# Every second weight unit, from the attention's output projection on, loaded by GpSimd through its own queue

## The chip, the cores and the metric

One Trainium2 chip. The program runs once on all 8 cores; the time is the device time of the slowest core, in microseconds.

## The reference

One inference step of a one-layer decoder trunk in float32: 512 prompt tokens and 8 sequences of 4 sample tokens, model width 2048, hidden width 8192, 256 memory tokens, 4 attention heads of 512.

```python
h = rms(x); u, bg, cg, v = split(h @ w_in)          # 4 x 1024 columns
x = x + concat([pool_mixer(u), bg * conv3(cg * v)]) @ w_out
q = rms(x) @ w_q;  k, v = rms(mem) @ w_k, rms(mem) @ w_v    # the prompt's; the sample's come from a cache
x = x + (softmax(q @ k.T / sqrt(512)) @ v) @ w_o
x = x + square(relu(rms(x) @ w_up)) @ w_down
y = rms(x)
```

Outputs are y for both groups of tokens, the new states of the pooling and the convolution, and the prompt's memory keys and values.

## The kernel before

**Tiling.** Each core takes 64 prompt rows and one sample sequence of 4, so T = 68 tokens, and every core reads all weights: 240 units of [128 partitions x 2048] float32, 1 MB each. The stages in order are mix (units 0 to 31), out (32 to 47), two slices of the keys and values (48 to 51), q (52 to 67), k (68 to 81), v (82 to 95), o (96 to 111), up (112 to 175) and down (176 to 239). o is the attention's output projection.

**A unit's way.** SyncE loads it into a slot of a ring (`raw`). ScalarE rounds each half of 1024 columns to float32r into `high` (line 694), DVE writes the difference raw - high over the raw unit as `low` (line 734), and TensorE multiplies: tokens' high part by high, tokens' low part by high, tokens' high part by low, 12 matmuls of 512 columns for a unit of o, up or down (line 1088). Its last matmul raises `units_used`. ScalarE, DVE and TensorE take the units strictly in their order; folds, norms, the softmax and other side work are placed between units by a written-out plan.

**Slots.** `RING = 8` slots serve all units. With unit 96 two further slots (`more_raw`, 8 and 9) come into use, free once block 1 of v (units 84 to 87) is used, and with unit 104 another two (10 and 11), free once v is done. `slots()` gives every unit its slot, the count of loads that the slot has then had (for the wait on its semaphore) and the unit that held the slot before. There is one semaphore per slot, `raw_loaded[slot]`.

**Who issues what.** All weight loads are issued by SyncE in order (lines 504, 506 and 512), each after a wait for `units_used` to pass the unit that had the slot before. How far loads run ahead of the products is set in the program by that wait alone. After the loads SyncE stores y in four pieces (line 516), each after its piece of the last norm. GpSimd issues small loads and stores of the states, stores the keys and values (line 536), waits for the scores (`scored`, 4) and loads the sample's cached values, 2 MB (line 538); its last instructions are waits for its stores.

Of the kernel before, what the change touches and what calls it, by code (L numbers as in the profile page):

```python
# [45 lines left out]
HD = HT * P  # L46
# [4 lines left out]
SLICE = D // CORES  # L51
# [3 lines left out]
RING = 8  # L55
# [22 lines left out]
def plan():  # L78

    first, last, units = {}, {}, 0  # L80
    for stage, blocks, whole in STAGES:
        for b in range(blocks):
            count = whole - 1 if stage == "k" and key_block(b)[0] == 0 else whole // 2 if (stage, b) == ("v", 0) else whole
            first[stage, b], last[stage, b] = units, units + count - 1
            units += count
    return first, last, units


FIRST, LAST, SPLITS = plan()
# [7 lines left out]
def own_rows(b):  # L97

    stage, j = b
    n = LAST[b] - FIRST[b] + 1  # L100
    if stage == "v_slice" or b == ("v", 0):
        return [(OWN_AT["v"] + 2 * i, OWN_AT["v"] + 2 * i + 1) for i in range(n)]
    if stage == "k":
        return [(OWN_AT["k"] + 2 * j + 2 - n + i,) for i in range(n)]
    return [(OWN_AT[stage] + {"q": 8, "v": 4, "o": 8}.get(stage, 0) * j + i,) for i in range(n)]


OWN_ROWS = {FIRST[b] + i: rows for b in FIRST if b[0] in OWN_STAGES for i, rows in enumerate(own_rows(b))}
SHARED_SPLITS = [n for n in range(SPLITS) if n not in OWN_SPLITS]
# [16 lines left out]
EXTRA = 2  # L126
EXTRA_FROM = [(FIRST["o", 0] + LAG["extra_0"], LAST["v", 1]), (FIRST["o", 0] + LAG["extra_1"], LAST["v", 3])]


def slots():  # L130

    free, out, held, loads = list(range(RING)), [], {}, {}
    for n in range(SPLITS):
        for i, (start, _) in enumerate(EXTRA_FROM):
            if n == start:
                free = [RING + EXTRA * i + e for e in range(EXTRA)] + free
        slot = free.pop(0)
        free.append(slot)
        held.setdefault(slot, []).append(n)
        loads[slot] = loads.get(slot, 0) + len(OWN_ROWS.get(n, (0,)))  # L140
        out.append((slot, loads[slot], held[slot][-2] if len(held[slot]) > 1 else None))
    return out


SLOTS = slots()


COPIES = {b: 0 if b == ("mix", 2) else 1 if b[0] == "v" else 2 for b in BLOCKS}
# [2 lines left out]
def copies_through(b):  # L151
    return sum(COPIES[x] for x in BLOCKS[:BLOCKS.index(b) + 1])
# [148 lines left out]
def build(nc, weights, mem, w_pool, own, cache_k, cache_v, x_t, params, band, state_pool, state_conv,  # L301
          y_t, kv_out, pool_prompt, conv_prompt, pool_sample, conv_sample):
    ctx = ExitStack()
    with ctx:
# [95 lines left out]
        def sem(name):  # L400
            return ctx.enter_context(nc.semaphore(name))

        raw_loaded = [sem(f"raw_loaded_{s}") for s in range(RING + EXTRA * len(EXTRA_FROM))]
        mem_loaded, w_pool_loaded, cache_k_loaded, cache_v_loaded = (sem(f"{n}_loaded") for n in ("mem", "w_pool", "cache_k", "cache_v"))
        par_loaded, state_loaded = sem("par_loaded"), sem("state_loaded")
        x_loaded = [sem(f"x_loaded_{p}") for p in range(PIECES)]
        high_ready, low_ready, units_used = sem("high_ready"), sem("low_ready"), sem("units_used")
# [23 lines left out]
        def raw(n):  # L431
            slot = SLOTS[n][0]
            return RAW[:, slot, :] if slot < RING else MORE_RAW[(slot - RING) // EXTRA][:, (slot - RING) % EXTRA, :]

        def low_of(n):

            slot = SLOTS[n][0]
            return RAW_LOW[:, slot, :] if slot < RING else MORE_LOW[(slot - RING) // EXTRA][:, (slot - RING) % EXTRA, :]

        def high_of(n):  # L440
            return HIGH[:, n % SPLIT, :]
# [30 lines left out]
        def piece(p):  # L472
            return slice(PK * p, PK * p + PK)

        def column(at_, n=PK, t=T):
            return PAR[:, at_:at_ + n].unsqueeze(2).broadcast_to([P, n, t])

        with nc.Block() as block:

            @block.sync  # L480
            def _(sp):
                for p in range(PIECES):
                    sp.dma_start(X[:, piece(p), :], x_t[:, piece(p), :]).then_inc(x_loaded[p], 16)
                sp.dma_start(PAR[:, :], params).then_inc(par_loaded, 16)
                for n in range(SPLITS):
                    other = OTHER_LOADS.get(n)
                    if other == "mem":
                        sp.dma_start(MEMR[:, :, :], mem).then_inc(mem_loaded, 16)
                    elif other == "w_pool":
                        sp.dma_start(W_POOL[:, :], w_pool).then_inc(w_pool_loaded, 16)  # L490
                    elif other == "cache_k":

                        sp.wait_ge(rows_stored, 16 * 5)
                        sp.wait_ge(units_used, LAST["mix", 3] + 1)
                        sp.dma_start(CACHE_K[:, :, :], cache_k).then_inc(cache_k_loaded, 16)
                    slot, _, before = SLOTS[n]
                    if before is not None:

                        sp.wait_ge(units_used, before + 1)
                    elif slot >= RING:  # L500

                        sp.wait_ge(units_used, EXTRA_FROM[(slot - RING) // EXTRA][1] + 1)
                    if n in SHARED_SPLITS:
                        sp.dma_start(raw(n), weights[SHARED_SPLITS.index(n)]).then_inc(raw_loaded[slot], 16)
                    elif len(OWN_ROWS[n]) == 1:
                        sp.dma_start(raw(n), own[OWN_ROWS[n][0]]).then_inc(raw_loaded[slot], 16)
                    else:

                        to = raw(n).rearrange("p (e k n) -> p e k n", e=2, n=SLICE)
                        cols = slice(0, SLICE) if n <= LAST["v_slice", 0] else slice(SLICE, 2 * SLICE)  # L510
                        for e, row in enumerate(OWN_ROWS[n]):
                            sp.dma_start(to[:, e, :, :], own[row].rearrange("p (k n) -> p k n", n=HD)[:, :, cols]).then_inc(raw_loaded[slot], 16)
                for p in range(PIECES):

                    sp.wait_ge(normal, PIECES * FINAL + p + 1)
                    sp.dma_start(y_t[:, piece(p), :], XG[:, piece(p), 0:T]).then_inc(y_stored, 16)
                sp.wait_ge(y_stored, 16 * PIECES)

            @block.gpsimd
            def _(pool):  # L520
                pool.dma_start(U[TH:UROWS, :], state_pool).then_inc(state_loaded, 16)
                pool.dma_start(Z[TZ:ZROWS, :], state_conv).then_inc(state_loaded, 16)
                pool.dma_start(BAND[0:UROWS, :, :], band).then_inc(state_loaded, 16)
                pool.wait_ge(state_loaded, 48)

                pool.wait_ge(copied, copies_through(("mix", 0)))
                pool.dma_start(pool_prompt, U[OWN - KEEP:OWN, :]).then_inc(rows_stored, 16)
                pool.dma_start(pool_sample[0:KEEP - DEC, :], U[TH + DEC:UROWS, :]).then_inc(rows_stored, 16)
                pool.dma_start(pool_sample[KEEP - DEC:KEEP, :], U[OWN:T, :]).then_inc(rows_stored, 16)
                pool.wait_ge(z_made, 2)  # L530
                pool.dma_start(conv_prompt, Z[OWN - TAPS + 1:OWN, :]).then_inc(rows_stored, 16)
                pool.dma_start(conv_sample, Z[T - TAPS + 1:T, :]).then_inc(rows_stored, 16)
                for n in (1, 0):

                    pool.wait_ge(kv_copied, 2 - n)
                    pool.dma_start(kv_out[n], KV[n][:, :, :]).then_inc(kv_stored, 16)
                pool.wait_ge(scored, 4)
                pool.dma_start(CACHE_V[:, :, :], cache_v).then_inc(cache_v_loaded, 16)
                pool.wait_ge(rows_stored, 16 * 5)
                pool.wait_ge(kv_stored, 32)  # L540

            @block.scalar
            def _(act):
# [140 lines left out]

                def cut(n):

                    slot, count, _ = SLOTS[n]
                    act.wait_ge(raw_loaded[slot], 16 * count)
                    if n >= SPLIT:

                        act.wait_ge(units_used, n - SPLIT + 1)
                    for half in range(HALVES):
                        cols = slice(HALF * half, HALF * half + HALF)
                        act.activation(high_of(n)[:, cols], raw(n)[:, cols], ACT.Copy).then_inc(high_ready, 1)  # L694
# [7 lines left out]
                for p in range(PIECES):  # L702
                    if p % (PIECES // EARLY_CUTS) == 0:
                        cut(p // (PIECES // EARLY_CUTS))
                    high_normal(MIX, p)
# [645 lines left out]
```

## Time and profile before

| | us |
|---|---|
| median of 3 runs | 836.87 (835.22 to 842.57) |
| the profiled execution | 845.65 |
| its span, slowest core (core 2) | 843.9 |
| spans of the eight cores | 828.2 to 843.9 |
| TensorE busy | 770.1 (91%) |
| DVE busy | 657.3 (78%) |
| ScalarE busy | 560.2 (66%) |
| GpSimd busy | 6.2 (1%) |
| packets of SyncE's DMA queue | 93.1% of 16 engines' span, 258.38 MB |
| packets of GpSimd's DMA queue | 1.1%, 2.94 MB |

Times of single operations come from the profiled execution, from the first instruction of a core on. Its own time is some 9 us above the median of the runs, and two of its cores had a lower granted clock than the rest. "Busy" of TensorE is from modelled ends of pipelined matmuls.

### The profile page before, as it was taken

The page shows a single profiled execution, that of the slowest core. Times are in us where ns is not written, and L with a number is a line of the kernel's source. Part 1 is how long each engine was busy: PE and PEld are TensorE (multiplying, and loading weights), DVE is VectorE, ACT ScalarE, POOL GpSimd, SP SyncE. Part 2 cuts the span into 40 slices and gives each one's busy share as a digit, 9 for nine tenths or more (in the row PEclk, how much of TensorE's full clock was granted, in tenths as well). Part 3 has the DMA queues.
Part 4 walks back from the last instruction along what each step waited for, and adds up shares of the span by engine and source line. Part 5 has one row for each costly group of instructions (what it writes and reads, how often), then busy time and mean ns, then how long its engine had stood idle before and what let it go on. Part 6 is the DMA issues. An engine that isn't in the chain of part 4 may idle for free.

```text
span 843.9 us, 9307 instructions; the slowest of 8 cores (828.2 to 843.9 us)
## 1 busy us (share of the span) xinstructions
PE 770.1 (91%) x3562; PEld 487.3 (58%) x3562; DVE 657.3 (78%) x741; ACT 560.2 (66%) x697; POOL 6.2 (1%) x15
## 2 busy tenths in 40 slices
PE   3959999999996978999979999999999999999993
PEld 2536666678554767875645666666666544554452
DVE  6748898988677967689778778888898767787783
ACT  5465767866666756677647667778777565766661
POOL 0000000000000000000000000000000000000000
PEclk9988999999998989888877889999999999999997
DMA  8999999999999866999999999999999999999953
GB/s 261 332 338 336 333 334 337 328 289 337 327 336 331 270 205 190 282 331 343 338 334 332 324 323 332 325 342 333 337 338 338 339 336 335 339 340 337 334 193 26
DMA packets 42092, 261.91 MB, mean 310 GB/s; under 512 B 6385, under 2 KB 11121, under 8 KB 11328
## 3 DMA queue, kind: packets, MB, share of 16 engines
q1 hardware_dynamic: 41472, 258.38, 93.1%
q0 software_dynamic: 576, 2.94, 1.1%
q8 instruction: 28, 0.46, 0.2%
q14 instruction: 16, 0.13, 0.1%
HBM read 260.08 MB, written 1.22 MB: 310 GB/s over the span
## 4 chain that ended last, share of the span: by engine, by line
PE 54%; DMA 28%; DVE 8%; ACT 6%; issue 2%; SPq 0%; DVEq 0%; ACTq 0%
PE main L1088 47%; DMA raw<-weights 14%; DMA more_raw<-weights 8%; DMA raw<-own 6%; DVE low L734 3%; ACT high L694 3%; PE scores L1209 2%; PE side L1242 2%; ACT main_out L576 1%; PE side L1117 1%; DVE mem_mixed L873 1%; PE side L1108 1%; PE scores L1007 1%; ACT mem_mixed L649 1%; DVE folded_sum L756 1%
## 5 line engine op out<-in xcount | busy, mean ns | idle before, releaser
L734 DVE TENSOR_TENSOR low<-raw,high 128x1024 fp32r<-128x1024 f32 x384 | 447.3, 1221 | 110.6 <-ACT high L694 110.2
L694 ACT ACTIVATE high<-raw 128x1024 fp32r<-128x1024 f32 x384 | 380.3, 1052 | 113.6 <-DMA raw<-weights 80.0
L1088 PE MATMUL main<-high,tokens 128*68 128x512 f32 x896 | 255.5, 409 | 3.2 <-issue 3.1
L1088 PEld LDWEIGHTS main<-high,tokens 128*68 128x68 f32 x896 | 128.3, 145 | 87.4 <-issue 4.2
L1088 PE MATMUL main<-high,hidden 128*68 128x512 f32 x512 | 140.2, 395 | 4.1 <-ACT high L694 3.7
L734 DVE TENSOR_TENSOR more_low<-more_raw,high 128x1024 fp32r<-128x1024 f32 x96 | 112.2, 1221 | 15.6 <-ACT high L694 15.5
L694 ACT ACTIVATE high<-more_raw 128x1024 fp32r<-128x1024 f32 x96 | 95.5, 1052 | 28.1 <-DMA more_raw<-weights 19.3
L1088 PE MATMUL main<-low,tokens 128*68 128x512 f32 x344 | 111.5, 406 | 1.1 <-DVE low L734 0.3
L1088 PEld LDWEIGHTS main<-high,hidden 128*68 128x68 f32 x512 | 68.6, 138 | 57.2 <-ACT high L694 10.1
L1088 PEld LDWEIGHTS main<-low,tokens 128*68 128x68 f32 x344 | 48.7, 144 | 36.9 <-DVE low L734 5.5
L576 ACT ACTIVATE main_out<-main 68x512 f32<-68x512 f32 (+2 forms) x52 | 28.0, 586 | 47.9 <-PE main L1088 47.3
L1088 PE MATMUL main<-low,hidden 128*68 128x512 f32 x168 | 53.8, 401 | 1.5
L1088 PE MATMUL main<-high,mix_high 128*70 128x512 f32 (+2 forms) x128 | 43.5, 423 | 12.7 <-ACT high L694 8.6
L1088 PE MATMUL main<-low,mix_high 128*70 128x512 f32 (+2 forms) x128 | 43.0, 419 | 2.3 <-DVE low L734 2.3
L1088 PE MATMUL main<-high,mix_low 128*70 128x512 f32 (+2 forms) x128 | 42.5, 415 | 0.0
L1088 PEld LDWEIGHTS main<-low,hidden 128*68 128x68 f32 x168 | 21.2, 138 | 23.8 <-DVE low L734 13.1
L1088 PE MATMUL main<-more_low,tokens 128*68 128x512 f32 x104 | 34.3, 413 | 0.0
L1088 PEld LDWEIGHTS main<-high,mix_high 128*70 128x70 f32 (+2 forms) x128 | 19.4, 156 | 25.6 <-ACT high L694 9.7
L1088 PE MATMUL main<-more_low,hidden 128*68 128x512 f32 x88 | 28.1, 401 | 1.3 <-DVE more_low L734 0.6
L1088 PEld LDWEIGHTS main<-low,mix_high 128*70 128x70 f32 (+2 forms) x128 | 19.4, 153 | 15.2 <-DVE low L734 3.2
L1088 PEld LDWEIGHTS main<-high,mix_low 128*70 128x70 f32 (+2 forms) x128 | 19.4, 152 | 12.7 <-issue 2.5
L1088 PE MATMUL main<-high,mem_mixed 128*128 128x512 f32 (+1 forms) x64 | 25.1, 403 | 0.9 <-DVE mem_mixed L873 0.9
(153 smaller groups left out, 589.0 us busy)
## 6 DMA issues: line engine op xcount, KB each, us to landing
raw<-weights SPq DMA_DIRECT2D x134, 1024.0 KB, 18.9
raw<-own SPq DMA_DIRECT2D x54, 1024.0 KB, 17.4
more_raw<-weights SPq DMA_DIRECT2D x42, 1024.0 KB, 23.6
more_raw<-own SPq DMA_DIRECT2D x6, 1024.0 KB, 15.2
raw<-own SPq DMA_DIRECT2D x8, 512.0 KB, 10.4
mem_rows<-mem SPq DMA_DIRECT2D x1, 2048.0 KB, 32.4
cached_keys<-cache_k SPq DMA_DIRECT2D x1, 2048.0 KB, 28.0
cached_values<-cache_v POOLq DMA_DIRECT2D x1, 2048.0 KB, 11.8
```

Source lines behind the costliest of these rows:

```text
L576: act.activation(MAIN_OUT[0:rows, c, 0:cols], main_bank(b, c)[0:rows, 0:cols], ACT.Copy).then_inc(copied, 1)
L649: act.activation(PM[pair][:, k, :, 0:OWN], side(what, pair, g)[:, kk * P:kk * P + P].rearrange("p (h t) -> p h t", t=OWN), ACT.Copy, scale ...
L694: act.activation(high_of(n)[:, cols], raw(n)[:, cols], ACT.Copy).then_inc(high_ready, 1)
L734: return dve.tensor_tensor(ins_out, whole, high.bitcast(F32), ALU.subtract)
L756: return dve.tensor_reduce(FOLDED_SUM[:, ks, :], rows, AX.X, ALU.add)
L873: ins = dve.scalar_tensor_tensor(PM[pair][:, k, :, OWN:2 * OWN], side(what, pair, g)[:, kk * P:kk * P + P].rearrange("p (h t) -> p h t", t ...
L1007: ins = pe.matmul(KV_SUMS[n][a], cols, rows, start=k == 0 and x == 0, stop=k == KT - 1 and x == 2)
L1088: ins = pe.matmul(main_bank(b, c)[0:rows, 0:cols], tokens, w[:, kk, cols * c:cols * c + cols], start=start and x == 0, stop=stop and x == ...
L1108: ins = pe.transpose(turned(F[:, c, :], PK, P)[:, x, :], MAIN_OUT[:, c, P * (x - skip):P * (x - skip) + P], ident)
L1117: ins = pe.transpose(out[:, x, :], MAIN_OUT[0:T, c, P * x:P * x + P], ident[0:T, 0:T])
L1209: ins = pe.matmul(SCORES[pair + 1], q[:, k, :, :].rearrange("p h t -> p (h t)"), rows[:, k, :], start=k == 0 and x == 0, stop=k == KT - 1 ...
L1242: ins = pe.matmul(out[:, P * kk:P * kk + P], MEMR[:, mt, P * k:P * k + P], PT[:, pair + 1, mt, :], start=mt == 0, stop=mt == MT - 1)
```

## The change

GpSimd issues the loads of units 96, 98, ..., 238 after everything that it did before; SyncE keeps all units below 96 and 97, 99, ..., 239. The body of SyncE's loop goes into a helper, `load_unit`, that both call, with the same wait for the slot and the same source and target. A second set of 12 semaphores, `raw_loaded_by_pool`, one per slot, counts GpSimd's loads, and `landings()` counts the loads of a slot separately for the two queues. ScalarE's cut waits for the semaphore of the queue that loaded the unit. Slots, their order, and all work of the other engines stay.

```diff
+POOL_LOADS = range(FIRST["o", 0], SPLITS, 2)
+
+
+def landings():
+
+    loads, out = {}, []
+    for n in range(SPLITS):
+        key = (SLOTS[n][0], n in POOL_LOADS)
+        loads[key] = loads.get(key, 0) + len(OWN_ROWS.get(n, (0,)))
+        out.append(loads[key])
+    return out
...
+        raw_loaded_by_pool = [sem(f"raw_loaded_by_pool_{s}") for s in range(RING + EXTRA * len(EXTRA_FROM))]
...
+        def landed(n):
+            return (raw_loaded_by_pool if n in POOL_LOADS else raw_loaded)[SLOTS[n][0]]
+
+        def load_unit(eng, n):
+
+            slot, before = SLOTS[n]
+            if before is not None:
+
+                eng.wait_ge(units_used, before + 1)
+            elif slot >= RING:
+
+                eng.wait_ge(units_used, EXTRA_FROM[(slot - RING) // EXTRA][1] + 1)
+            if n in SHARED_SPLITS:
+                eng.dma_start(raw(n), weights[SHARED_SPLITS.index(n)]).then_inc(landed(n), 16)
+            elif len(OWN_ROWS[n]) == 1:
+                eng.dma_start(raw(n), own[OWN_ROWS[n][0]]).then_inc(landed(n), 16)
...
-                    slot, _, before = SLOTS[n]
-                    if before is not None:
...
+                    if n not in POOL_LOADS:
+                        load_unit(sp, n)
...
                 pool.wait_ge(rows_stored, 16 * 5)
                 pool.wait_ge(kv_stored, 32)
+                for n in POOL_LOADS:
+                    load_unit(pool, n)
...
-                    slot, count, _ = SLOTS[n]
-                    act.wait_ge(raw_loaded[slot], 16 * count)
+                    act.wait_ge(landed(n), 16 * LANDED[n])
```

## Rows read from the trace of the kernel before

**Rows 1.** Cores: span and mean granted TensorE clock.
```profile
core 2: 843.9 us, clock 0.938
core 5: 834.5 us, clock 0.967
```

**Rows 2.** The page's 40 slices of the span: DMA busy tenths, GB/s moved.
```profile
DMA  8999999999999866999999999999999999999953
GB/s 261 332 338 336 333 334 337 328 289 337 327 336 331 270 205 190 282 331 343 338 334 332 324 323 332 325 342 333 337 338 338 339 336 335 339 340 337 334 193 26
```

**Rows 3.** Stretches of core 2: busy us (instructions) per engine, clock, DMA share, GB/s.
```profile
377.00:815.00 438.00, 425.93 (x1796) 247.05 (x1795) 351.50 (x348) 302.34 (x349) 0.00 (x0) 0.94 0.99 333
640.00:811.00 171.00, 164.16 (x674) 87.54 (x673) 130.37 (x115) 110.71 (x113) 0.00 (x0) 1.00 1.00 337
380.00:400.00 20.00, 19.31 (x76) 11.90 (x75) 18.67 (x19) 15.37 (x18) 0.00 (x0) 0.81 1.01 344
...
815.00:820.00 5.00, 4.89 (x22) 2.57 (x21) 4.05 (x5) 4.02 (x4) 0.00 (x0) 1.00 0.06 26
```

**Rows 4.** Chain that ended last, pieces in order: start us, us, what.
```profile
569.79 22.12 PE main L1088 x96
...
665.47 32.63 DMA raw<-weights
```

**Rows 5.** Waits of the whole span: us in total, times, longest us.
```profile
SPq L504 <- PE main L1088: 441.3, 163, 11.3
...
SPq L516 <- DVE gained L770: 40.2, 2, 39.9
...
ACT high L694 <- DMA raw<-weights: 80.0, 64, 6.8
```

**Rows 6.** Tile `more_raw`: ns min/median/max, first and last start; SyncE's issues in time.
```profile
L694 ACT ACTIVATE high<-more_raw x96: 1040/1053/1067, 377.7 to 818.6; 128x1024 fp32r<-128x1024 f32 x96
L504 SPq DMA_DIRECT2D more_raw<-weights x42: 327/328/4703, 411.8 to 785.0; - x42
...
352.65 1.73 SPq L506 DMA_DIRECT2D more_raw<-own  x2
```

**Rows 7.** ScalarE's timeline at the end: start us, us, [idle before <- releaser].
```profile
790.18 2.01 ACT L694 ACTIVATE high<-more_raw 128x1024 fp32r<-128x1024 f32 x2 [1.28 <-DMA more_raw<-weights]
...
811.98 2.01 ACT L694 ACTIVATE high<-raw 128x1024 fp32r<-128x1024 f32 x2 [0.99 <-DMA raw<-weights]
...
820.10 2.01 ACT L694 ACTIVATE high<-raw 128x1024 fp32r<-128x1024 f32 x2 [0.44 <-DMA raw<-weights]
822.57 2.01 ACT L694 ACTIVATE high<-raw 128x1024 fp32r<-128x1024 f32 x2 [0.45 <-DMA raw<-weights]
828.01 1.08 ACT L576 ACTIVATE main_out<-main 68x512 f32<-68x512 f32 x2 [3.43 <-PE main L1088]
```

**Rows 8.** GpSimd's timeline: start us, us, its last DMA issue.
```profile
342.37 0.55 POOL L538 DMA_DIRECT2D cached_values<-cache_v  x1 [134.98 <-PE scores L1209]
```

**Rows 9.** DMA issues: count, KB each, median us from issue to landing.
```profile
raw<-weights SPq DMA_DIRECT2D x134, 1024.0 KB, 18.9
...
more_raw<-weights SPq DMA_DIRECT2D x42, 1024.0 KB, 23.6
...
cached_values<-cache_v POOLq DMA_DIRECT2D x1, 2048.0 KB, 11.8
...
kv_out<-v_slice_out POOLq DMA_DIRECT2D x1, 256.0 KB, 8.2
...
pool_prompt<-u POOLq DMA_DIRECT2D x1, 60.0 KB, 5.8
```

**Rows 10.** Stretches beside the values' load, core 0 and then core 2.
```profile
346.00:348.00 2.00, 2.00 (x13) 1.73 (x12) 1.35 (x3) 1.39 (x5) 0.00 (x0) 1.00 0.98 418
...
345.00:350.00 5.00, 3.93 (x28) 3.55 (x27) 4.74 (x7) 4.20 (x6) 0.00 (x0) 1.00 0.98 283
```

**Rows 11.** The page's group of DVE's subtractions: busy us, mean ns.
```profile
L734 DVE TENSOR_TENSOR low<-raw,high 128x1024 fp32r<-128x1024 f32 x384 | 447.3, 1221 | 110.6 <-ACT high L694 110.2
```

More of the change, by code:

```diff
@@ L130, in slots @@
 def slots():
-    free, out, held, loads = list(range(RING)), [], {}, {}
+    free, out, held = list(range(RING)), [], {}
     for n in range(SPLITS):
@@ L139, in slots @@
         held.setdefault(slot, []).append(n)
-        loads[slot] = loads.get(slot, 0) + len(OWN_ROWS.get(n, (0,)))
-        out.append((slot, loads[slot], held[slot][-2] if len(held[slot]) > 1 else None))
+        out.append((slot, held[slot][-2] if len(held[slot]) > 1 else None))
     return out
 SLOTS = slots()
+POOL_LOADS = range(FIRST["o", 0], SPLITS, 2)
[6 more added lines that the diff above has]
+    return out
+LANDED = landings()
 COPIES = {b: 0 if b == ("mix", 2) else 1 if b[0] == "v" else 2 for b in BLOCKS}
@@ L476, in column @@
             return PAR[:, at_:at_ + n].unsqueeze(2).broadcast_to([P, n, t])
+        def landed(n):
[10 more added lines that the diff above has]
+                eng.dma_start(raw(n), own[OWN_ROWS[n][0]]).then_inc(landed(n), 16)
+            else:
+                to = raw(n).rearrange("p (e k n) -> p e k n", e=2, n=SLICE)
+                cols = slice(0, SLICE) if n <= LAST["v_slice", 0] else slice(SLICE, 2 * SLICE)
+                for e, row in enumerate(OWN_ROWS[n]):
+                    eng.dma_start(to[:, e, :, :], own[row].rearrange("p (k n) -> p k n", n=HD)[:, :, cols]).then_inc(landed(n), 16)
         with nc.Block() as block:
@@ L495, in _ @@
                         sp.dma_start(CACHE_K[:, :, :], cache_k).then_inc(cache_k_loaded, 16)
-                    slot, _, before = SLOTS[n]
-                    if before is not None:
[L499 to L512, printed above, removed]
+                    if n not in POOL_LOADS:
+                        load_unit(sp, n)
                 for p in range(PIECES):
```

## The prediction

> **What bounds the kernel now.** I read the cores' spans first, then the page's slices, the chain that ended last, and the waits. All eight cores have the same picture; the profiled one is the slowest, at a lower granted clock than most [rows 1]. The DMA engines are busy in 9 tenths or more of nearly every slice, mostly at 322 to 343 GB/s, except for a dip around 275 to 340 us [rows 2]. So after the attention stage the kernel is bound by bytes: 0.99 of the DMA engines' time and 333 GB/s from 377 to 815 us, 1.00 and 337 GB/s from 640 to 811 [rows 3]. One weight unit is 1.049 MB, which at 337 GB/s is 3.11 us. The same number is in ScalarE's cuts, each pair of which waits for a landing: seven intervals from 790.18 to 811.98 are 3.11 us each [rows 7]. TensorE needs less: eight units take it 22.1 us, 2.77 each [rows 4]. While the ring of slots is full (the dip, then the "up" stage) the chain is TensorE's; it drains the ring by 0.34 us a unit, and from 665 us the chain is DMA, TensorE in short pieces between transfers, the first of them 32.63 us [rows 4]. Those 32 us against 3.11 a unit say that some ten units are in flight: SyncE has nearly the whole ring queued, and waits for slots (441 us for the wait at line 504 alone), not the DMA engines for SyncE [rows 5]. ScalarE is what waits for transfers [rows 5].
>
> The end has three parts: the bytes (nearly all moved by 815), one stretch of 5 us with 0.06 of the engines busy, which is one of sixteen [rows 3], and 5.4 us from the last landing (822.57) to the last product (828.01) [rows 7], then the last norm and the stores.
>
> **The change, part by part.** From unit 96 on, 144 units are left; 72 move to GpSimd.
>
> *Issue.* SyncE's issue of such a load takes 0.33 us at the median and up to 4.7 us [rows 6]. That goes for 72 units, at no gain: SyncE mostly waits for slots, and a load issued 4.7 us earlier joins a queue of some 32 us. GpSimd pays 0.55 us for a 2 MB load [rows 8], 72 x 0.55 = 40 us on an engine that did next to nothing before: zero. A late issue would count where the queue is short. That is where the ring is full of landed units, and there the units wait for TensorE instead: the first one of the change, issued at 352.65, is cut at 377.7 [rows 6], and 25 us cover a transfer that takes 19 to 24 us at the median [rows 9].
>
> *Waits.* GpSimd's loads stand behind the values' load, which goes out at 342.37 [rows 8], 10 us before 352.65, and behind two waits for stores long done by then. Behind each slot wait on GpSimd only the next odd slot's load is queued, and every unit waits for the same counter as before. ScalarE waits for one semaphore per cut, as before. Zero. SyncE's y stores are behind one load less; they wait 40 us anyway [rows 5].
>
> *Can GpSimd's queue carry it?* Its 2 MB landed in 11.8 us, 178 GB/s, beside SyncE's own [rows 9]. On core 0 the DMA engines moved 418 GB/s from 346 to 348 us, when that load and SyncE's were both on the way; on core 2 the row of the same phase is 283 [rows 10]. So the new queue has no ceiling under 337, and the lower row I read as short queues filling. I take a change of 0 for the rate. Bounds: the best long row, 344 [rows 3], against 337 would take 2% of 438 us, 9 us, off; 283 for 333, kept up for 438 us, would add 438 x (333 / 283 - 1) = 77 us. I hold the first for possible and give the second a few in a hundred, since every transfer of it would have to run like one with an empty queue behind it.
>
> DVE is in its subtractions, 1.22 us each, for much of the time [rows 11]; GpSimd's issue took 0.55 us [rows 8]. The Trainium skill's page "SBUF — State Buffer", section "Who interferes with whom", says that a GpSimd DMA can be starved while it generates descriptors, because the vector engine in a two-port mode holds the port. [...]
>
> *The order of landing.* Before, one queue lands units in order, 3.11 us apart. Now two queues feed the same engines. The rows on how they share: GpSimd's small stores landed in 5.8 us (60 KB) and 8.2 us (256 KB) while SyncE's 1 MB loads took 19 to 24 [rows 9]. So GpSimd's queue doesn't stand behind SyncE's; it gets its turn at once. If the turns are even, each queue moves a unit in 6.2 us, each has five or six in flight, and as the issues alternate, so do the landings, again 3.11 us apart: zero in the steady part. At the very end it is not: unit 238 (GpSimd) finishes with half of 239 still to come, which then has the engines alone, so the last two land 1.6 us apart instead of 2.5 [rows 7]. ScalarE's first half (1.0 us) and DVE's two (2.4 us [rows 11]) end 1.9 us after the last landing for 238, TensorE ends 238 at about +2.9 and 239 at +5.7, for 5.4 now: +0.3, say +0.5.
>
> *Start of the new order.* At 352.65 a few older units are still coming on SyncE's queue; GpSimd's first ones pass them and delay them by one or two units' time, 3 to 6 us. ScalarE comes to the units after them only at 377.7 [rows 6], so this is inside their slack. What it costs beyond is drained with the ring, which TensorE does 0.34 us a unit until 665: nothing reaches the end as long as the engines stay busy.
>
> **Sum.** 0 (issue) + 0 (waits) + 0 (rate) + 0 (steady order) + 0.5 (end) on the profiled execution's own 845.65 us (843.9 span). That one is 1% over the median of the runs, 836.87 of 835.22 to 842.57, so the forecast for the median is 837.4, taken as 838.
>
> **Rivals.**
>
> *GpSimd's units run ahead.* If the engines serve its queue first, or it gains a lead and keeps it, landed GpSimd units sit in slots while SyncE's, the odd ones, are what ScalarE waits for. In the steady part this is free: a pair takes TensorE 5.5 us against 6.2 of bytes. At the end, with m of SyncE's units to come, there are 3.11m us of transfers but 2 x 2.77m of products: 2.43m beyond the last landing, where 5.4 are spent now. It decides from m = 3; with the full half ring, m = 6, it is 14.6 - 5.4 = +9 us: 846, just over 1% slower. For it: the quick landings of small stores. Against: those tell of a turn, not of precedence, and slots bind both queues to the same counter. Chance 0.16.
>
> *The rate falls with two queues* (more switching on each engine, one engine hit harder). 2% of 438 us is 9 us, 846; more is open upward to the bound above. For it: the 283 on core 2. Against: core 0. Chance 0.11.
>
> *The rate rises, or the lagging engine catches up.* 344 for 337 gives -9 (828). The one engine that is alone at 815 to 820 costs up to 7 us on this core; SyncE's issues of up to 4.7 us look as if some queue was full, and halving that queue could even it out. Against it: 1.00 of the engines' time is already used [rows 3]. Time 828 to 830. The Trainium skill ("DMA: Bandwidth & Descriptors", "Rules for kernel authors") speaks against any such gain: loads spread over issuing engines run on the same DMA engines and interleave. It would give 837 by itself. Chance 0.15.
>
> *Nothing changes in kind*, the forecast: chance 0.58, with its own range 833 to 842.
>
> **Numbers.** A measurement of this kernel tells about 1% (8.4 us) from no change. Faster: 0.12 of the third rival's 0.15 and 0.02 of the forecast's edge, 0.14. Slower: 0.21 of the 0.27 of the first two, which sit just over the bound, and 0.02 of the forecast's other edge, 0.23. Same: the rest, 0.63. The range takes both neighbours, 828 on one side and 846 with some of the open upper end on the other: 828 to 850.
>
> **What would show it.** Right: GpSimd's queue carries some 75 MB; DMA share 1.00 and 335 to 339 GB/s from 640 us; SyncE's longest issue under 2 us; ScalarE's waits for DMA in the last 150 us alternate little, about 1 us before each cut; the last product 5 to 7 us after the last landing. Running ahead: waits of about 1 us or more only before SyncE's units, none before GpSimd's, and ten units' products in a row at the end. Rate: under 331 GB/s in the same window. Gain: over 341 GB/s, or no lone engine at the end. The forecast is wrong first of all if the sharing isn't even.

## The result and the profile after

| | before | after |
|---|---|---|
| median of 21 runs each, us | 839.18 | 842.74 |
| ratio, with its 95% interval | | 1.0036 [1.002, 1.0051] |
| profiled execution, us | 845.65 | 838.45 |
| its slowest core's span, us | 843.9 (core 2) | 836.6 (core 3) |
| last landing to last product, mean of eight cores, us | 5.35 | 7.40 |
| the same, shortest and longest core | 4.76, 5.75 | 6.17, 8.77 |
| GB/s from 620 to 800 us, mean of eight cores | 336.4 | 335.6 |

The changed kernel is slower by 0.36%, 3.0 us at 839. That is far inside the bound of 1%, but it is not zero: the interval leaves out 1. The ratio leaves out executions in which one die (cores 0 to 3 or 4 to 7) was slower at a lower granted clock, here and below, so it is not quite the quotient of the medians.

The two profiled executions are the other way round. In the one before, cores 2 and 3 had a lower clock (0.938 and 0.933), and the one after is the fastest of its 21, 4.3 us under their median. They serve for shapes, not for the difference.

The two rows on the last landing come from the landings read unit by unit: a unit has landed when the last of its sixteen parts has raised its semaphore, and it is used when its last matmul has raised `units_used`.

The cores of the changed kernel:

```profile
core: us from the first to the last instruction, mean granted TensorE clock
core 0: 833.5 us, clock 0.970
core 1: 828.2 us, clock 0.969
core 2: 830.8 us, clock 0.969
core 3: 836.6 us, clock 0.968
core 4: 829.6 us, clock 0.972
core 5: 836.3 us, clock 0.970
core 6: 835.8 us, clock 0.969
core 7: 832.7 us, clock 0.970
```

All eight have the same clock and still differ by 8 us. Keep cores 0, 3, 5 and 6 in mind, the four longest.

The page's slices and queues, and its issues of the weights' loads (which answer to [rows 2] and [rows 9]):

```profile
DMA  8999999999999765999999999999999999999971
GB/s 264 322 340 331 336 332 338 333 312 340 327 337 331 254 213 198 288 322 340 339 339 318 338 335 339 332 337 333 336 335 336 329 338 338 340 327 333 337 277 27
...
q1 hardware_dynamic: 31104, 182.88, 65.9%
q0 software_dynamic: 10944, 78.44, 27.8%
...
raw<-weights SPq DMA_DIRECT2D x91, 1024.0 KB, 23.8
...
raw<-weights POOLq DMA_DIRECT2D x43, 1024.0 KB, 27.8
more_raw<-weights POOLq DMA_DIRECT2D x21, 1024.0 KB, 27.8
more_raw<-weights SPq DMA_DIRECT2D x21, 1024.0 KB, 31.3
```

The change does what it says: 75.5 MB more on GpSimd's queue. Both queues carry the same transfers in about the same time.

Stretches of core 3 (columns as in [rows 3]):

```profile
377.00:815.00 438.00, 418.32 (x1800) 238.81 (x1799) 352.60 (x351) 302.32 (x353) 36.58 (x68) 0.98 0.99 333
640.00:811.00 171.00, 162.38 (x663) 87.98 (x663) 129.09 (x116) 108.43 (x114) 12.37 (x23) 0.99 0.99 334
380.00:400.00 20.00, 20.00 (x83) 11.86 (x82) 18.68 (x19) 15.52 (x17) 1.61 (x3) 0.91 0.99 338
```

The long stretch has the 333 GB/s and 0.99 that it had before. The kernel is bound by bytes as before, and the bytes take as long.

What changed is the order in which ScalarE's work is released. Its timeline at the end, core 3:

```profile
788.82 2.01 ACT L718 ACTIVATE high<-more_raw 128x1024 fp32r<-128x1024 f32 x2 [2.99 <-DMA more_raw<-weights]
790.73 1.99 ACT L718 ACTIVATE high<-raw 128x1024 fp32r<-128x1024 f32 x2
794.37 3.90 ACT L718 ACTIVATE high<-raw 128x1024 fp32r<-128x1024 f32 x4 [1.65 <-DMA raw<-weights]
800.82 3.90 ACT L718 ACTIVATE high<-raw 128x1024 fp32r<-128x1024 f32 x4 [2.55 <-DMA raw<-weights]
807.00 2.01 ACT L718 ACTIVATE high<-raw 128x1024 fp32r<-128x1024 f32 x2 [2.28 <-DMA raw<-weights]
808.92 1.99 ACT L718 ACTIVATE high<-more_raw 128x1024 fp32r<-128x1024 f32 x2
811.36 2.02 ACT L718 ACTIVATE high<-more_raw 128x1024 fp32r<-128x1024 f32 x2 [0.46 <-DMA more_raw<-weights]
813.29 3.88 ACT L718 ACTIVATE high<-raw 128x1024 fp32r<-128x1024 f32 x4
822.60 1.08 ACT L601 ACTIVATE main_out<-main 68x512 f32<-68x512 f32 x2 [5.43 <-PE main L1112]
```

Before, each cut of two halves waited, every 3.11 us [rows 7]. Now four halves run in a row and then comes one long wait, every 6.2 to 6.5 us (the cuts at 794.37, 800.82 and 807.00). The waits of ScalarE from 640 to 822 us, first before (core 2), then after (core 3):

```profile
ACT high L694 <- DMA raw<-weights: 43.8, 39, 1.9
...
ACT high L694 <- DMA more_raw<-weights: 17.7, 16, 2.1
```

```profile
ACT high L718 <- DMA raw<-weights: 42.6, 19, 2.9
...
ACT high L718 <- DMA more_raw<-weights: 18.5, 8, 3.2
```

The sum is the same (61.5 and 61.1 us), in half as many waits, each twice as long. Unit by unit, core 3 (us; "waited" is from landing to cut):

```
unit  by       landed   cut      waited
230   GpSimd   787.20   790.73   3.52
231   SyncE    794.35   794.37   0.02
232   GpSimd   793.42   796.28   2.86
233   SyncE    800.80   800.82   0.02
234   GpSimd   799.86   802.74   2.87
235   SyncE    806.98   807.00   0.02
236   GpSimd   805.82   808.92   3.10
237   SyncE    811.34   811.36   0.02
238   GpSimd   811.33   813.29   1.95
239   SyncE    813.80   815.18   1.38
```

Up to unit 236 each queue lands a unit every 6.0 to 6.5 us here, and every 6.2 to 6.3 us on the mean of units 180 to 236 on each of the eight cores, so turns are even. But on this core a GpSimd unit lands about a microsecond *before* the SyncE unit that precedes it in order. While bytes are the bound this costs nothing. At the end it does: 237 and 238 land together and 239 only 2.5 us later, so three units' products follow one landing. The chain of core 3 at the end, and of core 2 before:

```profile
773.91 33.06 DMA raw<-weights
...
809.37 13.20 PE main L1112 x56
```

```profile
782.26 32.90 DMA more_raw<-weights
...
817.55 10.43 PE main L1088 x44
```

The last stretch of products is longer by twelve matmuls, one unit. Such a count depends on where TensorE last waited, and in the kernel before it is anything from 32 to 56 over the eight cores; the time from the last landing to the last product is the better measure.

Where does the order come from? From the first loads of the change, core 3:

```
unit  by       issued   first part  landed
94    SyncE    346.49   356.59      361.38
95    SyncE    350.12   362.50      367.73
96    GpSimd   350.69   361.55      362.68
97    SyncE    350.50   369.01      373.52
98    GpSimd   354.84   367.98      369.70
99    SyncE    359.46   375.67      379.64
```

Units 96 and 97 are issued within 0.2 us, but 97 stands behind 94 and 95 on its queue and 96 behind no other weight unit. Unit 97 lands 10.8 us later than 96. That gap was expected to be drained. It isn't here: from an even unit's landing to the next odd one's it is 8.0 us at unit 112 and 7.4 at unit 224 on this core. On core 4 it is 3.7 us at unit 96, 2.2 at 112 and 3.2 at 224. For the pairs of units 180 to 235, with the time from last landing to last product beside it:

```
core                      0    1    2    3    4    5    6    7
gap at unit 96, us       7.0  4.8  6.1 10.8  3.7  8.1  7.8  4.0
gap even to odd, us      6.3  1.9  2.1  7.6  3.1  6.3  6.1  2.8
last landing to product  8.4  7.0  6.2  8.8  6.2  8.2  7.5  7.0
```

The four cores with a gap above 6 are the four longest, by 5.2 us on their mean (835.6 us for 830.3). But only 1.6 us of that lies behind the last landing (8.2 for 6.6); 3.2 us lie before it, as their last unit lands later (812.9 for 809.7). With one queue the gap is 3.0 to 3.4.

### The profile page after: what moved, and what is told of

Its sections match the earlier page's. It is cut to its first block, busy times and chain, and to the rows that moved or that the text cites. A ratio compares the mean times of both kernels' runs of the same rounds, so it can differ in the third digit from the quotient of the medians.

```text
span 836.6 us, 9306 instructions; the slowest of 8 cores (828.2 to 836.6 us)
## 1 busy us (share of the span) xinstructions
PE 754.6 (90%) x3562; PEld 473.8 (57%) x3562; DVE 655.9 (78%) x741; ACT 557.0 (67%) x697; POOL 44.9 (5%) x87
## 4 chain that ended last, share of the span: by engine, by line
PE 46%; DMA 34%; DVE 10%; ACT 6%; issue 2%; SPq 0%; DVEq 0%; ACTq 0%
PE main L1112 40%; DMA raw<-weights 30%; DVE low L758 5%; DMA raw<-own 4%; ACT high L718 3%; PE scores L1233 1%; PE side L1266 1%; ACT main_out L601 1%; DVE mem_mixed L897 1%; DVE folded_sum L780 1%; PE side L1141 1%; ACT mem_mixed L674 1%; PE scores L1031 1%; PE side L1132 1%; ACT mem_turned_high L607 0%
## 5 line engine op out<-in xcount | busy, mean ns | idle before, releaser
L1112 PE MATMUL main<-high,tokens 128*68 128x512 f32 x896 | 247.5, 398 | 4.9 <-issue 3.2
L1112 PEld LDWEIGHTS main<-high,tokens 128*68 128x68 f32 x896 | 122.9, 139 | 87.4 <-issue 5.6
L1112 PE MATMUL main<-low,tokens 128*68 128x512 f32 x344 | 108.7, 397 | 1.7 <-DVE low L758 0.8
L1112 PEld LDWEIGHTS main<-low,tokens 128*68 128x68 f32 x344 | 46.8, 139 | 37.6 <-DVE low L758 8.1
L506 POOL DMA_DIRECT2D raw<-weights x43 | 23.1, 538 | 241.8 <-PE main L1112 241.8
```

Of the source, the lines that this page charges most:

```text
L506: eng.dma_start(raw(n), weights[SHARED_SPLITS.index(n)]).then_inc(landed(n), 16)
L1112: ins = pe.matmul(main_bank(b, c)[0:rows, 0:cols], tokens, w[:, kk, cols * c:cols * c + cols], start=start and x == 0, stop=stop and x == ...
```

## The experiments

Each kernel is the changed kernel with one edit. Ratios are against the kernel before, run on the same chip; its median was 838.82 us beside the first four kernels and 830.82 beside the last four. "Gap" is the time from an even unit's landing to the next odd one's (mean of units 180 to 235, shortest and longest core), and "tail" that from the last landing to the last product.

| kernel | median | ratio | gaps, us | mean tail, us |
|---|---|---|---|---|
| tail_sp | 837.86 | 0.9993 [0.9966, 1.0019] | 1.1 to 5.6 | 5.17 |
| all_pool | 837.48 | 0.9989 [0.9968, 1.001] | 3.0 to 3.5 | 5.35 |
| held | 842.25 | 1.0053 [1.0029, 1.0076] | -3.2 to 0.7 | 8.68 |
| late_pool | 851.5 | 1.0157 [1.0129, 1.0186] | 7.1 to 7.8 | 17.85 |
| held_half | 834.37 | 1.0045 [1.002, 1.0069] | -4.0 to 2.4 | 8.05 |
| odd_pool | 834.95 | 1.0042 [1.0013, 1.0071] | -1.7 to 3.2 | 7.21 |
| act_queue | 837.9 | 1.0072 [1.0032, 1.0111] | -3.3 to 0.2 | 8.31 |
| far_lead | 838.29 | 1.0084 [1.0051, 1.0116] | 2.4 to 10.5 | 7.76 |

The tails and gaps come from the one profiled execution of each kernel. In late_pool only units from 228 on are split, so most pairs of its gap are SyncE's alone. The theory: the loss is the order of landing at the end, and nothing else about the second queue. The rivals: the software queue itself costs something (rate or issue), or two queues on the same engines do.

### One queue again for the last twelve units

```diff
-POOL_LOADS = range(FIRST["o", 0], SPLITS, 2)
+POOL_LOADS = range(FIRST["o", 0], SPLITS - 12, 2)
```

> GpSimd loads every second unit from 96 to 226; the last twelve units (228 to 239) are all SyncE's again. Theory of the order (the changed kernel loses its 3 us because near the end GpSimd's units are landed while SyncE's are still to come, so the last landing has 7.4 us of work behind it on the mean of the cores in place of 5.35): the last landing is followed by 5 to 6 us of work on every core, and the ratio to the kernel before is 0.999 to 1.002. Theory of the rate (two queues, or the software queue, cost bandwidth all along): the last landings come later, the work behind them is irrelevant, and the ratio stays at 1.003 to 1.005.

0.9993 [0.9966, 1.0019], and the tail is back at 4.74 to 5.55 us on all eight cores. Sixty-six units still come by GpSimd, with gaps of up to 5.6 us. The end of the chain, core 5, which is the slowest:

```profile
782.62 30.26 DMA raw<-weights
...
815.27 4.86 PE main L1112 x20
```

Both sizes came as expected, with two tails just under 5 us. The loss is gone when the last twelve units are in one queue; the 420 us or so of two queues before them (352 to 775 us) cost nothing that is seen. The interval still leaves room for 1.6 us of it.

### All of them by GpSimd

```diff
+POOL_LOADS = range(FIRST["o", 0], SPLITS)
```

> GpSimd loads every unit from 96 on, SyncE none: one queue again, so the order of landing is that of the products, but all through the software queue. Theory of the order: the ratio is 0.998 to 1.002, with 5 to 6 us behind the last landing. Theory of the rate: what 72 units through GpSimd's queue cost is doubled by 144, a ratio of 1.006 to 1.009, with under 335 GB/s from 640 to 800 us.

0.9989 [0.9968, 1.001]. The queues of the page, and the chain's end on core 0:

```profile
q0 software_dynamic: 21312, 153.94, 54.7%
q1 hardware_dynamic: 20736, 107.38, 39.5%
```

```profile
776.52 34.78 DMA more_raw<-weights
...
813.70 10.39 PE main L1112 x44
```

151 MB by the software queue, at 337.1 GB/s (620 to 800 us, mean of eight cores), with tails of 4.82 to 5.76 us, as before the change, and the 44 matmuls of core 2 before at the end of this chain. A software queue alone is as good as SyncE's here. What costs is that there are two.

### GpSimd held back until SyncE's last unit has landed

To take the lead away, GpSimd's first weight load waits for the landing of unit 95:

```diff
+                held = FIRST["o", 0] - 1
+                pool.wait_ge(landed(held), 16 * LANDED[held])
                 for n in POOL_LOADS:
```

> As the changed kernel, but GpSimd holds its first weight load (unit 96) until SyncE's unit 95 has landed, some 12 to 17 us later. In the changed kernel's trace cores 0, 3, 5 and 6 have unit 97 landing 7 to 11 us after 96 and keep a gap of about 6 us to the end; the other four keep about 2 to 3 us. Theory of the lead set at the start: with the hold the gap from an even unit's landing to the next odd one's is under 3.5 us on all eight cores to the end, the work behind the last landing is 6 to 7 us on all, and the ratio is 1.000 to 1.002. Theory of precedence (the engines prefer GpSimd's queue): the gap grows back to 6 us within the stage, and the ratio is 1.003 to 1.005, or a little more for the late first unit.

That missed: 1.0053 [1.0029, 1.0076]. GpSimd's timeline on core 6:

```profile
365.16 0.55 POOL L508 DMA_DIRECT2D more_raw<-own  x1 [20.73 <-DMA raw<-own]
365.70 0.54 POOL L508 DMA_DIRECT2D raw<-own  x1
```

It went out at 365.16 where unit 97 had been issued at 353.95; 97 landed at 367.00 and 96 at 373.75. The wait overshot: now SyncE leads. The gap is -5.7 to -7.5 us at unit 96 and -3.2 to 0.7 over units 180 to 235. So it shrinks, but not to 3.1: on six cores the odd unit still lands *before* the even one, and the tails are 7.6 to 10.1. The gap does not grow towards 6 us, as it would if the engines preferred GpSimd's queue. The chain of core 6:

```profile
774.49 33.53 DMA raw<-weights
...
810.41 15.98 PE main L1114 x68
```

Two units more than before the change on core 2. So a lead of either queue begins where the second one starts, and goes with a long tail. The experiment failed to make an even order and shows the mechanism from its other side.

### GpSimd held back by one unit less

```diff
+                held = FIRST["o", 0] - 2
+                pool.wait_ge(landed(held), 16 * LANDED[held])
```

> As the changed kernel, but GpSimd's first weight load waits for unit 94 of SyncE to land, not 95, one unit earlier than in the run that held for 95. There the gap from an even unit's landing to the next odd one's went from about +6 or +2.5 us (changed kernel) to -3 to +0.7, and the work behind the last landing grew to 8.7 us (ratio 1.0053). Theory now: what counts is how far this gap is from the even 3.1 us, to either side. This hold should put it between: 0 to 5 us on all cores, 6.2 to 7.5 us behind the last landing, and a ratio of 1.001 to 1.003, below both. Rival, that any hold costs in itself by the late first unit: the ratio is 1.004 to 1.006 again whatever the gap.

Also missed: 1.0045 [1.002, 1.0069], gaps of -4.0 to 2.4. The hold is still too long: unit 96 goes out 5.0 to 8.9 us after 97, and its first part lands 7.3 to 10.2 us later still. By the ratio alone the rival is not excluded, as it too gave 1.004 to 1.006. Against it stands the trace: the last landing is at 804.0 us on the mean of the cores, no later than in odd_pool (805.1) and act_queue (804.5), where nothing is held, and the tail is 2.7 us longer than with one queue. The eight cores of this one execution form a scale:

```
gap   2.4  1.6  0.9  -0.5  -0.9  -1.2  -3.2  -4.0
tail  6.7  6.9  7.1   8.5   8.2   8.2   9.1   9.7
```

Nearly in order, the further a core is from the even 3.1, the longer its tail.

### The lead made larger

SyncE's first load of the new order waits until GpSimd's second has landed:

```diff
+                    if n == FIRST["o", 0] + 1:
+                        sp.wait_ge(landed(n + 1), 16 * LANDED[n + 1])
```

> As the changed kernel, but SyncE's load of unit 97 waits until GpSimd's unit 98 has landed, which gives GpSimd a lead of one to two more units at the start and nothing else. Theory that the lead lasts to the end and costs there: the gap from even to odd landings is 10 to 14 us from the start to 224 us before the end and beyond, the work behind the last landing is 10 to 13 us, and the ratio is 1.006 to 1.010. Rival, that the slots pull the queues together again: the gap is 6 us or less by the last stage, and the ratio is that of the changed kernel, 1.003 to 1.005, or less.

1.0084 [1.0051, 1.0116], the largest loss but one. The ratio is as expected, the way to it is not: gaps of 10 us and more to the end were expected on all cores, and tails of 10 to 13. All cores begin with a gap of 10 to 13 us at unit 96. Four keep a large one (8.5, 7.1, 7.0 and 10.5; tails 9.1, 8.2, 8.4 and 10.2); on the other four it falls by unit 124 to 2.7 to 5.2 (tails 6.0 to 7.3). The chain of core 7, with the gap of 10.5:

```profile
798.14 18.76 PE main L1114 x80
```

Eighty matmuls, three units more than before the change on core 2. So a lead can shrink, in the first thirty units, but does not have to. What makes it shrink on one core and not on another stays open.

The loss, 7.0 us [4.2, 9.6], is far more than the mean tail grew (2.4 us). Part of it is the hold itself: from 360 to 380 us the DMA engines moved 307 GB/s on the mean of the cores, where it was 330 in the changed kernel, which is 1.3 us of bytes moved later. The rest is open.

### The even units through ScalarE's own queue

```diff
-                for n in POOL_LOADS:
-                    load_unit(pool, n)
...
+                    for m in POOL_LOADS:
+                        ...
+                        if needs == n - SPLIT:
+                            load_unit(act, m)
```

ScalarE issues the same loads between its cuts, ahead of its wait for the landing. Its wait for `units_used` before a cut moves ahead of that wait too.

> The even units from 96 on are issued by ScalarE, through its own hardware queue, in place of GpSimd: each just ahead of the cut whose slot wait allows it. Two queues again, but none of software. Theory of the order: ScalarE's issues come some us late of SyncE's, so the odd units lead and the gap from even to odd is away from 3.1 us; 6.5 to 9 us behind the last landing, ratio 1.002 to 1.006. Rival, that the loss comes from the software queue: the ratio is 0.999 to 1.001, with 5.3 us behind the last landing. ScalarE's 72 issues of about 0.3 us are 24 us on an engine that is 67% busy.

1.0072 [1.0032, 1.0111], where 1.002 to 1.006 was expected, with a mean tail of 8.31 us, as expected. The queues:

```profile
q1 hardware_dynamic: 31104, 182.88, 66.5%
q10 hardware_dynamic: 10368, 75.50, 26.5%
```

Two hardware queues, no software queue in the weights at all, and the loss is there. It is more than the tail accounts for (2.96 us above one queue's 5.35, where 0.72% of 830.82 is 6.0 us, 2.7 to 9.2 by the interval). ScalarE's issues in its stream may be the rest, but other kernels have such a rest without them (see below).

### The odd units by GpSimd instead of the even ones

```diff
+POOL_LOADS = range(FIRST["o", 0] + 1, SPLITS, 2)
```

> GpSimd takes the odd units 97 to 239, SyncE the even ones; GpSimd now has the last unit. Its first load again passes SyncE's older units. Theory of the order: unit 97 now lands with or before 96, so an odd unit's landing comes up to 3 us before to 1 us after the even one below it; 7.5 to 9.5 us behind the last landing, ratio 1.003 to 1.006. Rival, that the last unit matters (GpSimd's last one finishes first if its queue is served better): 5 to 6 us behind the last landing, ratio 1.000.

1.0042 [1.0013, 1.0071], gaps of -1.7 to 3.2, tails of 6.4 (at gaps of 2.9 and 3.2) to 8.5 (at -1.7). GpSimd's lead now works on the second unit of each pair and brings it closer to, or ahead of, the first: the gap is smaller than an even one, not larger. The tails are shorter than the expected 7.5 to 9.5 us on five cores, but on none is one as short as the 5 to 6 us of the rival, though GpSimd has the last unit. Two cores are near the even gap, and have the shortest tails.

### The second queue for the last six even units only

```diff
+POOL_LOADS = range(SPLITS - 12, SPLITS, 2)
```

> Only units 228, 230, ..., 238 are GpSimd's; all before and between are SyncE's. GpSimd's queue is empty when it starts, with about eleven of SyncE's units in flight. With even turns each GpSimd unit lands some 9 us after its issue, so all six are there far ahead of their neighbours: a lead of five units, made on purpose at the end alone. Theory of the order: SyncE's last five or six units land at the end 3.1 us apart with two units of work each, so 9 to 13 us lie behind the last landing, and the ratio is 1.005 to 1.010. Theory of the rate: six units in the second queue cost a twelfth of what 72 do, a ratio of 1.000.

1.0157 [1.0129, 1.0186], above the 1.005 to 1.010 that was expected, since that took a part of the tail for slack again. Six loads on an empty queue beside one with ten units waiting, on core 6:

```
unit  by       issued   landed   cut      waited
227   SyncE    749.26   797.43   797.45    0.02
228   GpSimd   752.59   764.47   799.36   34.90
230   GpSimd   758.69   770.56   803.15   32.59
236   GpSimd   786.40   797.54   815.87   18.33
```

```profile
749.26 48.17 DMA raw<-weights
...
799.82 35.38 PE main L1112 x152
```

Unit 228 lands 11.9 us after its issue and sits in its slot for 34.9, while 227, which is needed first, takes 48.2 us where one queue took some 32 [rows 4]. By the time it comes, TensorE has 152 matmuls to do. The last landing is at 810.1 us on the mean of the cores, no later than elsewhere; all of the loss is in the products behind it, 17.85 us.

### All of them together

Over the 48 cores of the changed kernel and of held, held_half, far_lead, act_queue and odd_pool, a straight line gives the tail as 6.3 us + 0.50 x (distance of the gap from 3.1), with a scatter of 0.33. One queue has 5.2 to 5.35. For the changed kernel the mean distance is 2.0 us: 6.3 + 1.0 = 7.3, and 7.40 is measured. So of the 2.05 us that the mean tail grew, some 0.9 belongs to two queues at the end even when their landings alternate evenly, and some 1.1 to the lead. The time goes by the slowest core: the four with a gap above 6 have a mean tail of 8.2, 2.9 us over 5.35. That this is near the 3.0 us [1.7, 4.3] of the ratio proves little, since the tails are those of the fastest execution of 21.

The tails do not carry the whole loss. The spans of all cores are on record for every execution. Over the executions in which every core had a granted clock above 0.955 (two for late_pool, 4 to 18 for the others), the mean core's span grew like this over that of the kernel before:

```
                 tail_sp  all_pool  late_pool  held  held_half  odd_pool  act_queue  far_lead
span grew, us      0.0     -0.3       11.5      5.3     4.0       4.0        5.5       6.8
tail grew, us     -0.2      0.0       12.5      3.3     2.7       1.9        3.0       2.4
```

With a standard error of 0.5 to 1.1 us, nothing is lost where the end belongs to one queue, and the tail is all of it where the second queue has only the end. Where two queues run from unit 96 to the end, 1.3 to 4.4 us come on top. The changed kernel itself has 835.1 us over 15 such executions, 4.2 above the 830.9 us of the kernel before beside the first four experiments, if the two may be compared. Where this rest sits is not shown: there is one trace of each kernel, and none of the kernel before beside the last four. That the changed kernel's loss belongs to the last twelve units is shown by tail_sp, where none of it is left; that it is all in the tail is not shown.

No version beats the kernel before; all_pool and tail_sp are level with it.

## Why the prediction was right or wrong, step by step

**Issue, 0: right.** GpSimd's loads take 0.54 us each beside DVE's subtractions, 0.551 at most over all cores, so nothing of a starved queue is seen in them. SyncE's issues lost their stalls, and it was worth nothing, as costed. The row for [rows 6]'s 327/328/4703:

```profile
L506 POOL DMA_DIRECT2D more_raw<-weights x21: 537/537/540, 407.0 to 777.0; - x21
L506 SPq DMA_DIRECT2D more_raw<-weights x21: 327/328/328, 409.5 to 780.5; - x21
```

The longest issue of a SyncE unit from 97 on, over all cores, is 1.55 us (3.8 to 4.7 before).

**Waits, 0: right.** GpSimd waits for TensorE's counter, for slots, and no new wait of another engine stands in the profile. The one thing that a wait did was put there by hand, in held, held_half and far_lead.

**Rate, 0: right**, inside bounds of -9 and +77 us that turned out far too careful: 335.6 GB/s for 336.4, and 336.1 to 338.0 in every experiment, with one queue or two, software or hardware. The 0.23% less would be 1.0 us of 438, and the experiments differ by more among themselves. The row of 283 GB/s was no sign of a lower rate. The Trainium skill ("DMA: Bandwidth & Descriptors", "Rules for kernel authors") has it that spreading loads over issuing engines gives no bandwidth, and the runs agree with it to 1%.

**Even turns: right**, each queue 6.2 to 6.3 us a unit on the mean of every core. The Trainium skill ("DMA: Bandwidth & Descriptors", "Queues, rings and completion order") says that each DMA engine goes round robin between the queues that have work, packet by packet; the landings, 6.2 to 6.3 us apart on either queue, agree with that.

**"If the turns are even ... so do the landings, again 3.11 apart": wrong.** This is the first step that failed. Even turns say how fast each queue goes, and not which of them is ahead; they don't set the offset to an even one. The landings were 7.6 and -1.3 us apart on core 3, and close to 3 and 3 only on cores 4 and 7. The four cores that started with a gap of 7.0 us or more kept one above 6; on cores 1 and 2 it fell from 4.8 and 6.1 us to 1.9 and 2.1. Taken for itself the steady part was still free, as the rival "GpSimd's units run ahead" said.

**"What it costs beyond is drained with the ring": wrong for the order, right for the delay.** The delay of units 94 to 99 was covered by slack (unit 97 waited 3.5 us to be cut after it had landed, on core 3). But the gap that arose there, 3.7 to 10.8 us at unit 96, is not a delay, and the ring does not drain it: on four cores it was there to the end. The step mixed the two.

**"+0.3, say +0.5" at the end: mis-sized.** Where the order was even (core 4) the tail is 6.2 us for 5.35: +0.8; the line above gives +0.9. The last two cuts there ran without a pause:

```profile
806.06 2.01 ACT L718 ACTIVATE high<-more_raw 128x1024 fp32r<-128x1024 f32 x2 [1.07 <-DMA more_raw<-weights]
808.71 3.90 ACT L718 ACTIVATE high<-raw 128x1024 fp32r<-128x1024 f32 x4 [0.64 <-DMA raw<-weights]
```

The last two landings are 1.2 us apart, not 1.6. With the lead the tail is longer by 2.05 us on the mean core and by 2.9 on the four longest.

**The rival "GpSimd's units run ahead", 0.16: its mechanism happened, on half of the cores, and its threshold was wrong.** "2.43m beyond the last landing, where 5.4 are spent now ... decides from m = 3" took the 5.4 us for slack into which products could be put. But TensorE has no pause in them. On core 2 before, its 44 matmuls run on from 817.55 us, 5.0 us ahead of the last landing; the first half of unit 239 is cut 1.1 us after it has landed, and TensorE comes to it only 2.5 us after, when unit 238 is done. Then its twelve matmuls take 2.9 us. A unit that has still to be multiplied comes on top of that, so it costs from the first unit on. late_pool tried that rival at its full m = 6: forecast +9, measured +13.2 us (0.0157 x 838.82), tail +12.5.

**The rival of a gain, 0.15: none came.** The engine that was alone at 815 to 820 us [rows 3] is not seen after:

```profile
810.00:815.00 5.00, 5.00 (x24) 2.95 (x23) 5.00 (x6) 4.54 (x5) 0.00 (x0) 1.00 0.35 146
815.00:820.00 5.00, 5.00 (x23) 3.02 (x22) 4.54 (x4) 2.17 (x3) 0.00 (x0) 1.00 0.00 0
```

That may not be the second queue's doing. The lag of the last part of unit 239 behind the one before it was 7.1 us on core 2 and 0.2 to 3.4 on the others before, 0.1 to 0.8 after, 0.4 to 4.9 in all_pool (one queue), and up to 2.7 and 3.0 in held and late_pool (two). The last landing was at 812.2 us on the mean of the six cores at full clock before and at 811.3 on the eight after. A gain of 1 us is neither shown nor excluded.

Of the signs, the 75 MB, the rate and SyncE's longest issue came as said. The waits of ScalarE do not "alternate little" (core 3), and the last product came 6.2 to 8.8 us after the last landing where 5 to 7 were expected. "No lone engine", named as a sign of a gain, came without one.

In sum, "within 1%" and the range of 828 to 850 held, and the side of the small change was the right one. The time itself was 842.7 for 838, just outside the forecast's own 833 to 842; 2.3 us of that is the median before, 839.18 over 21 runs for 836.87 over three. Two things under it were not right: the zero for the steady order stood on a landing order that most cores did not have, and what this order costs at the end was put at 0.5 us, where the tail grew by 2.05 us on the mean core and the time by 3.0. That the total came out near is owed to the size of the thing: an end wrong by 2 to 3 us hides in 838.

## What to carry to other kernels

When a stream of loads that is bound by bytes is split over two queues, ask for the order of landing at its end and not only for its rate. Here each queue got even turns, so the one that started empty passed the units waiting in the other and could stay ahead for hundreds of microseconds. That was free as long as the consumer was faster than the bytes, and cost at the end: about half a microsecond of tail for each microsecond away from even alternation, and 0.9 us for the second queue itself. Here the last units belong in one queue, in the order in which they are used. The time from the last landing to the last product is not slack: TensorE was busy all through it, and each further unit of work that came due there added to it.

## What was not expected of the hardware

- On four of the eight cores the order set in the first few loads was still there 128 units and some 400 us later (7.4 of 10.8 us on core 3). Holding one queue back by a semaphore turned the lead round rather than removing it.
- The same program on eight cores of the same clock settled into different gaps (1.9 to 7.6 us). The tails that go with them differ by 2.6 us, the last landings by 6.8, of spans that differ by 8.4.
- The queue filled by GpSimd was in no way worse than SyncE's for 1 MB loads: 337.1 GB/s, ratio 0.9989 [0.9968, 1.001], 0.54 us an issue.
- SyncE's issues stalled for up to 4.7 us with all units in flight on its queue, and 1.55 us at most with half of them there; in neither case was it on the path.
